# RWKV-7 block of a hybrid decoder step: inverse roots by logarithm and exponential, decay scan restarted by a maximum

## The chip, the cores and the metric

The kernel runs on one core of a Trainium2 chip. The metric is the device time of one launch in microseconds; lower is better.

## The reference, cut to what matters

The model is a two-layer decoder step for 272 prompt positions (16 learned ones and 256) and 8 running sequences of 4 tokens, 304 token columns in all, width 2048. Layer 0 mixes by causal pooling, layer 1 by RWKV-7; each is followed by a gated MLP with a causal convolution. The change is in RWKV-7 alone:

```python
decay = jnp.exp(-jnp.exp(wlog))
kk = heads(k * p['rwkv_kk'][j])
kk = kk / jnp.maximum(jnp.sqrt(jnp.sum(kk * kk, axis=-1, keepdims=True)), 1e-12)
...
def step(S, inp):                       # one token of one head
    sa = jnp.einsum('bhvk,bhk->bhv', S, a_t)
    S = S * w_t[:, :, None, :] + sa[..., None] * b_t[:, :, None, :] + v_t[..., None] * k_t[:, :, None, :]
    y = jnp.einsum('bhvk,bhk->bhv', S, r_t)
...
var = jnp.mean(jnp.square(y - mean), axis=-1, keepdims=True)
yn = (y - mean) * lax.rsqrt(var + GN_EPS)          # per head of 64, GN_EPS = 64e-5
```

There are 32 heads of 64 channels. The scan over tokens is done in chunks of 64 tokens, with running products of the decay inside a chunk.

## The kernel before, in words

Everything is kept transposed: channels on the 128 partitions, 304 tokens along the free axis. Each engine has its own hand-written program, and counting semaphores order them; within an engine the order is that of the code. A wait stands in the program of the engine that waits, so what is behind it on the same engine waits too.

Outside the rwkv pipeline the kernel is a stream of matmuls with fp32 weights that ScalarE and VectorE split into a high and a low part (L826, L1106), three matmuls for each tile (L540 to L542). The ffn loops (`in..`) hold, besides those splits, a Silu on ScalarE (L888). The norms between the layers take a root on ScalarE (`norm_root`, L831).

After the projections k, v and r comes the rwkv pipeline (`pipeline`, L377, called on each engine): 16 pairs of heads, each of 128 partitions. `iteration(t, par)` runs three pairs at once: the operands of pair t+1 (`operands`), the triangular inverses of pair t (`inverse`), the chunk chain of pair t-1 (`chain`), and the last part of the group norm of pair t-2 (`finish`). It is called for t = -1 to 17; the first three and the last three calls leave out what has no pair. t = 2 to 13 are in a hardware loop of two iterations each. Below, an iteration of full content is called a steady pair.

Each iteration has five steps, `s_` = 0 to 4, and then a closing part. In every step of a full iteration:
- TensorE does the inverse's products (L661, L672, L673) and the chain's: a row product (L686, L690), a transpose (L702), the product with the inverse (L706), the state and output products (L711 to L713).
- ScalarE takes the chain's results from PSUM (L945 RHS for L706, L951 SA for L711, L961 the output) and the inverse's (L936, L937).
- VectorE masks the inverse's products (L1251), builds what TensorE transposes (L1260), and writes the state (L1279, L1282), which waits for L712.

Between them lie the operands' lines, spread over the steps:
- **Key norm.** TensorE sums the squared keys over each head into bank 7 (L730, step 0). ScalarE takes the root from there (L974, end of step 0, signal `kkroot`). VectorE raises it to at least 1e-12 (L1227), inverts it (L1228) and multiplies the keys (L1229) in step 1, `norms`. TensorE writes bank 7 again for the decay (L734, step 1), and so waits for `kkroot`.
- **Decay.** ScalarE makes it in step 1 by a tanh and an exponential (L978, L980, signal `gates_ready`). VectorE, in step 2 (`decays`), copies the decays at the starts (the first token of each 64-token chunk of the prompt and of each running sequence) into `ZD`, puts zeros in their place, and runs one scan over 304 tokens that multiplies by DEC and adds ZD (L1221), so that the product restarts; then it takes the reciprocal (L1223).
- **Second gate.** In step 2 TensorE's L747 and ScalarE's L985 and L987; VectorE uses them in steps 3 and 4.

ScalarE's part that the change touches, in step 0 and at the end:

```python
if operands and s_ == 0:
    act.wait_ge(kksum_mm, n + 1)
    activation(TC[:, 0:TOK], bank[7][:, 0:TOK], ACT.Sqrt).then_inc(kkroot, 1)
```

**Group norm,** in the closing part: mean by TensorE (L772), centring on VectorE (L1295), squares on ScalarE (L996), their sum by TensorE (L782), then scale and epsilon on VectorE (L1304, `var_ready`), the root on ScalarE (L998, `gnroot`). TensorE waits for `var_ready` before it writes the gate into bank 7 (L800). The reciprocal (L1271), the product (L1272), the affine map on ScalarE (L969) and the last two operations on POOL are done in step 0 of the next iteration. Between L1304 and the next iteration VectorE also masks the gram products (L1315 to L1323, after TensorE's L787) and adds up the new states (L1326, L1327).

Activation tables aren't in the kernel's code: the build puts a table load (ACT_TABLE_LOAD in the profile, with the line of the activation behind it) where the loaded table doesn't have the next function.

## Time and profile before

| | |
|---|---|
| median of 3 runs | 2983.73 us (2980.21 to 2984.5) |
| profiled execution | 2979.82 us |
| its span | 2977.9 us |
| granted TensorE clock, mean | 0.972 |
| TensorE busy | 2796.0 us, 94% |
| VectorE, ScalarE, POOL busy | 60%, 48%, 16% |
| rwkv pipeline | from about 1350 to 2008 us |

The span is the time between the first and last instruction of the profiled execution; its own time is measured as for the other runs. Busy shares are averages over stages: the timelines of one iteration tell which engine waits for which. In a timeline a row has the start in us, the length, engine, line, operation, tiles and shapes; xN says that N instructions were merged; a bracket gives the idle time of that engine just before it and who ended it. Times are from the span's start.

### The profile page before, as it was taken

How to read it: one execution, taken by the hardware profiler on the slowest of the kernel's cores; microseconds unless marked ns; L12 is line 12 of the kernel's file. 1: busy time of each engine (PE TensorE's matmuls, PEld its weight loads, DVE VectorE, ACT ScalarE, POOL GpSimd, SP SyncE). 2: the span in 40 equal slices, each digit the busy share in tenths (PEclk: the TensorE clock that was granted, in tenths of full speed). 3: DMA queues.
4: the chain of work that ended last, by engine and by line, in shares of the span. 5: the costliest groups of instructions: out<-in, count | busy, mean ns of one | idle time of the engine just before them, and what ended most of it. 6: DMA issues, size and time to landing. Idle time of an engine off the chain costs nothing.

```text
span 2977.9 us, 58716 instructions
## 1 busy us (share of the span) xinstructions
PE 2796.0 (94%) x20120; PEld 2706.7 (91%) x20120; DVE 1782.2 (60%) x2745; ACT 1438.7 (48%) x2621; POOL 470.8 (16%) x851
## 2 busy tenths in 40 slices
PE   3899999999999699997999999979899999999997
PEld 2799999999999699996888888859899999999997
DVE  7656546554564876336777777734665546654654
ACT  1577435543453454334555555533477435543552
POOL 4211001110113100000222222222121001110112
PEclk7899999999999899999999999979999999999999
DMA  3554444444444444440100000005455544454444
GB/s 122 155 165 153 162 158 149 162 160 156 156 146 159 151 152 159 155 163 25 30 30 28 23 28 25 27 33 194 138 163 166 169 163 163 161 169 163 162 145 144
DMA packets 113650, 381.81 MB, mean 128 GB/s; under 512 B 12080, under 2 KB 22960, under 8 KB 113328
## 3 DMA queue, kind: packets, MB, share of 16 engines
q1 hardware_dynamic: 113584, 380.95, 38.8%
q8 instruction: 39, 0.64, 0.1%
q14 instruction: 27, 0.22, 0.0%
HBM read 368.30 MB, written 12.60 MB: 128 GB/s over the span
## 4 chain that ended last, share of the span: by engine, by line
PE 89%; DVE 6%; ACT 2%; issue 2%; POOL 0%; DMA 0%; DVEq 0%; ACTq 0%; POOLq 0%
PE bank L540 24%; PE bank L542 24%; PE bank L541 24%; PE bank L673 2%; PE bank L672 2%; PE bank L661 2%; PE bank L618 1%; PE bank L696 1%; PE bank L706 1%; DVE pext L1359 1%; PE bank L787 1%; ACT L978 1%; PE bank L777 1%; PE bank L778 1%; PE bank L711 1%
## 5 line engine op out<-in xcount | busy, mean ns | idle before, releaser
L1106 DVE TENSOR_TENSOR wlo<-raw,whi 128x1024 fp32r<-128x1024 f32 (+1 forms) x672 | 793.2, 1195 | 774.8 <-ACT whi L826 774.1
L540 PE MATMUL bank<-h_hi,whi 128*128 128x290 f32 (+1 forms) x3520 | 1060.3, 301 | 46.6 <-DVE h_lo L1132 39.3
L826 ACT ACTIVATE whi<-raw 128x1024 fp32r<-128x1024 f32 (+1 forms) x672 | 685.2, 1032 | 834.6 <-PE bank L542 813.8
L542 PE MATMUL bank<-h_hi,wlo 128*128 128x290 f32 (+1 forms) x3520 | 1058.4, 301 | 0.0
L541 PE MATMUL bank<-h_lo,whi 128*128 128x290 f32 (+1 forms) x3520 | 1057.1, 300 | 0.0
L540 PEld LDWEIGHTS bank<-h_hi,whi 128*128 128x128 f32 x3520 | 669.3, 190 | 50.5 <-issue 44.9
L541 PEld LDWEIGHTS bank<-h_lo,whi 128*128 128x128 f32 x3520 | 669.5, 190 | 0.0
L542 PEld LDWEIGHTS bank<-h_hi,wlo 128*128 128x128 f32 x3520 | 669.3, 190 | 0.0
L540 PE MATMUL bank<-act_hi,whi 128*128 128x304 f32 (+1 forms) x1376 | 410.3, 298 | 1.1 <-DVE act_lo L1191 1.1
L542 PE MATMUL bank<-act_hi,wlo 128*128 128x304 f32 (+1 forms) x1376 | 410.6, 298 | 0.0
L541 PE MATMUL bank<-act_lo,whi 128*128 128x304 f32 (+1 forms) x1376 | 410.0, 298 | 0.0
L1498 POOL COPY ulast<-uext 128x2 f32 x172 | 140.9, 819 | 1360.8 <-ACT uext L873 1360.8
L540 PEld LDWEIGHTS bank<-act_hi,whi 128*128 128x128 f32 x1376 | 258.8, 188 | 1.6 <-DVE act_lo L1191 1.6
L541 PEld LDWEIGHTS bank<-act_lo,whi 128*128 128x128 f32 x1376 | 259.0, 188 | 0.0
L542 PEld LDWEIGHTS bank<-act_hi,wlo 128*128 128x128 f32 x1376 | 258.8, 188 | 0.0
L1179 DVE SCALAR_TENSOR_TENSOR conv<-uext,fpar,conv 128x320 f32<-128x320 f32 (+1 forms) x344 | 188.1, 547 | 69.4 <-ACT conv L884 39.9
L884 ACT ACTIVATE conv<-uext,fpar 128x320 f32<-128x320 f32 (+1 forms) x172 | 111.7, 650 | 59.8 <-ACT uext L873 59.8
L673 PE MATMUL bank<-xt,t 128*128 128x128 f32 x736 | 137.5, 276 | 0.1
L661 PE MATMUL bank<-xm,lt 128*128 128x128 f32 x736 | 111.8, 284 | 9.7 <-ACT xm L1003 8.9
L672 PE MATMUL bank<-t,xt 128*128 128x128 f32 x608 | 118.2, 276 | 1.3 <-DVE t L1251 1.3
L673 PEld LDWEIGHTS bank<-xt,t 128*128 128x128 f32 x736 | 109.3, 192 | 0.3 <-DVE t L1251 0.3
L661 PEld LDWEIGHTS bank<-xm,lt 128*128 128x128 f32 x736 | 93.7, 192 | 14.1 <-ACT xm L1003 9.3
(221 smaller groups left out, 3402.6 us busy)
## 6 DMA issues: line engine op xcount, KB each, us to landing
raw<-W_all SPq DMA_DIRECT2D x648, 512.0 KB, 3.3
s0bd<-wkv_st SPq DMA_DIRECT2D x16, 512.0 KB, 3.5
raw<-W_all SPq DMA_DIRECT2D x32, 192.0 KB, 3.1
wkv_out<-sout SPq DMA_DIRECT2D x16, 288.0 KB, 2.1
l<-L_all SPq DMA_DIRECT2D x16, 256.0 KB, 2.6
x<-xT SPq DMA_DIRECT2D x4, 608.0 KB, 5.9
x_spill<-x SPq DMA_DIRECT2D x1, 2432.0 KB, 7.2
x<-x_spill SPq DMA_DIRECT2D x1, 2432.0 KB, 8.5
```

The source lines that it names most:

```text
L540: mm_(acc, wh, xh, start=first, stop=False)
L541: mm_(acc, wh, xl, start=False, stop=False)
L542: return mm_(acc, wl, xh, start=False, stop=last)
L618: mm = mm_(bank[2 * q + i][:, 0:TOK], RAW[q][:, w], pdiff_all[:, k, :], start=c == 0, stop=c == 3)
L661: mm = mm_(bank[2 + z][:, cols(i)], LT[:, c, :], XM[:, c, :], start=True, stop=True)
L672: mm_(bank[4 + z][:, cols(i)], XT[par][:, c, :], T1[:, c, :], start=True, stop=True)
L673: mm = mm_(bank[4 + z][:, cols(2 + i)], T1[:, c, :], XT[par][:, c, :], start=True, stop=True)
L826: activation(WHI[q][:, 0:n], RAW[q][:, 0:n], ACT.Copy).then_inc(whi_ready, 1)
L884: activation(conv[i][:, 0:w], uext[i][:, 0:w], ACT.Identity, bias=fpar[:, ds(col), 3], scale=fpar[:, ds(col), 0])\
L1106: tt(WLO[q][:, 0:n], RAW[q][:, 0:n], WHI[q][:, 0:n].bitcast(f32), ALU.subtract).then_inc(wlo_ready, 1)
L1179: ins = stt(conv[i][:, 0:w], uext[i][:, tap:tap + w], fpar[:, ds(col), tap], conv[i][:, 0:w], ALU.mult, ALU.add)
L1498: nc.gpsimd.tensor_copy(ulast[:, ds(col), 0:2], uext[i][:, p:p + 2].rearrange("p (o b) -> p o b", o=1))
```

## The change

The key norm: VectorE raises the sum of squares in bank 7 to at least 1e-24 and writes it to TC (`root_floor`, step 0, signal `kkmax_ready`). ScalarE takes the logarithm of 65536 times that, and then the exponential of -0.5 times it, with a bias that cancels the factor; TC then holds the inverse root. VectorE's maximum and reciprocal in step 1 go. TensorE's L734 waits for `kkmax_ready` instead of `kkroot`.

The group norm: ScalarE takes the logarithm of the variance plus epsilon straight from bank 7, once TensorE's sum is there (this now signals `var_ready`), and the exponential of -0.5 times it. VectorE's L1304 and the reciprocal L1271 go.

The decay scan: at each token the state is the maximum of the former state and ZD, times the decay. ZD is a constant row, zero and at the starts one, written once by POOL before the pipeline. VectorE's copies and fills at the starts go.

The rest is bookkeeping: the numbers of step signals in an iteration, and two waits of VectorE on itself that move from `norms` and `decays` to the head of `b_rows`.

```diff
@@ -55,8 +57,10 @@
 GN_EPS = 64e-5
 LORA = 96
-RSTEPS = 10
+RSTEPS = 7
 DECAY_SCALE = -float(np.exp(-0.5))
+NORM_FLOOR = 1e-24
+LN_SCALE = 65536.0
 
 
@@ -317,6 +321,7 @@
      var_mm, var_ready, gnroot, scaled, affine, out_ready, wkv_stored) = [sem(n) for n in RSEMS]
     xset_ready = [sem(f"xset_ready{z}") for z in range(2)]
+    kkmax_ready = sem("kkmax_ready")
 
     LV = 5
@@ -729,7 +734,7 @@
                         mm_(bank[7][:, 0:TOK], bones, TB[:, 0:TOK], start=True, stop=True).then_inc(kksum_mm, 1)
                     if operands and s_ == 1:
-                        pe.wait_ge(kkroot, n + 1)
+                        pe.wait_ge(kkmax_ready, n + 1)
                         pe.wait_ge(l2_loaded[m], (8 * n + 16) if m == 0 else (8 * n + 8))
                         mm_(bank[7][:, 0:TOK], L2[m][:, 0:128], hidden[:, 0, :], start=True, stop=True).then_inc(z_mm, 1)
@@ -970,8 +975,11 @@
                         act.wait_ge(out_ready, t - 1)
                     if operands and s_ == 0:
-                        act.wait_ge(kksum_mm, n + 1)
-                        activation(TC[:, 0:TOK], bank[7][:, 0:TOK], ACT.Sqrt).then_inc(kkroot, 1)
+                        act.wait_ge(kkmax_ready, n + 1)
+                        steps.done(activation(TC[:, 0:TOK], TC[:, 0:TOK], ACT.Ln, scale=LN_SCALE))
+                        steps.wait()
+                        activation(TC[:, 0:TOK], TC[:, 0:TOK], ACT.Exp, scale=-0.5, bias=0.5 * math.log(LN_SCALE))\
+                            .then_inc(kkroot, 1)
                     if operands and s_ == 1:
 
@@ -994,8 +1002,10 @@
                     act.wait_ge(centered, j + 1)
                     activation(SQ, YY[m], ACT.Square).then_inc(ycsq_ready, 1)
+                    act.wait_ge(var_mm, j + 1)
+                    activation(SD, bank[7][:, 0:TOK], ACT.Ln, scale=1.0 / HS, bias=GN_EPS).then_inc(var_ready, 1)
                     act.wait_ge(var_ready, j + 1)
-                    activation(SD, SD, ACT.Sqrt).then_inc(gnroot, 1)
+                    activation(SD, SD, ACT.Exp, scale=-0.5).then_inc(gnroot, 1)
                 if operands:
                     act.wait_ge(gate_mm, n + 1)
@@ -1050,7 +1060,7 @@
                 elif name == "o":
                     act.wait_ge(chunk_clear, 1)
-                    pipeline(iteration, act.Fori, steps, 2)
+                    pipeline(iteration, act.Fori, steps, 3)
                     split_rows("o", lambda k, i: r_all[:, k, :], end("v"))
 
@@ -1207,28 +1217,24 @@
                 lev = lambda l, k: con("lev")[:, 128 * l:128 * l + 128].rearrange("p (o w) -> p o w", o=1).broadcast_to([128, k, 128])
 
+                def root_floor():
+                    vec.wait_ge(kksum_mm, n + 1)
+                    ts(TC[:, T], bank[7][:, T], NORM_FLOOR, None, ALU.max).then_inc(kkmax_ready, 1)
+
                 def decays():
 
                     vec.wait_ge(gates_ready, n + 1)
-                    for z, d in zip(starts(ZD), starts(DEC)):
-                        ins = copy(z, d)
-                    link(ins)
-                    for d in starts(DEC):
-                        ins = nc.vector.memset(d, 0.0)
-                    link(ins)
                     if later(n):
                         vec.wait_ge(pend_ready, n)
-                    link(nc.vector.tensor_tensor_scan(PPT[:, T], DEC[:, T], ZD, 0.0, ALU.mult, ALU.add))
-
-                    nc.vector.reciprocal(PIN[:, T], PPT[:, T])
+                    link(nc.vector.tensor_tensor_scan(PPT[:, T], ZD, DEC[:, T], 0.0, ALU.max, ALU.mult))
+                    steps.done(nc.vector.reciprocal(PIN[:, T], PPT[:, T]))
 
                 def norms():
                     vec.wait_ge(kkroot, n + 1)
-                    link(ts(TC[:, T], TC[:, T], 1e-12, None, ALU.max))
-                    link(nc.vector.reciprocal(TC[:, T], TC[:, T]))
-                    stt(NKK[:, T], k_all[:, n, :], kk_neg[:, ds(n)], TC[:, T], ALU.mult, ALU.mult)
+                    steps.done(stt(NKK[:, T], k_all[:, n, :], kk_neg[:, ds(n)], TC[:, T], ALU.mult, ALU.mult))
 
                 def b_rows():
+                    steps.wait()
                     vec.wait_ge(kp_ready, n + 1)
                     tt(KP[:, T], KP[:, T], k_all[:, n, :], ALU.mult)
@@ -1241,7 +1247,7 @@
                     stt(TB[:, T], r_all[:, n, :], par("rk", n), KP[:, T], ALU.mult, ALU.mult).then_inc(rkk_ready, 1)
 
-                steps_n = {1: norms, 2: decays, 3: b_rows, 4: k_rows}
+                steps_n = {0: root_floor, 1: norms, 2: decays, 3: b_rows, 4: k_rows}
                 for s_ in range(LV):
                     tail = s_ < TAIL_LV
@@ -1268,7 +1274,6 @@
                     if finish and s_ == 0:
                         vec.wait_ge(gnroot, t - 1)
-                        link(nc.vector.reciprocal(SD, SD))
                         tt(YY[par_], YY[par_], SD, ALU.mult).then_inc(scaled, 1)
                     if operands and s_ in steps_n:
@@ -1299,9 +1304,6 @@
                         ins = copy(TK[m][i][:, 4, :], bank[5][:, 128 * i:128 * i + 128])
                     ins.then_inc(tok_vec, 1)
-                if chain:
-                    vec.wait_ge(var_mm, j + 1)
-                    ts(SD, bank[7][:, T], 1.0 / HS, GN_EPS, ALU.mult, ALU.add).then_inc(var_ready, 1)
                 if operands:
 
@@ -1530,8 +1532,11 @@
             pool.wait_ge(h_ready, H_BEFORE["o"])
             pool.wait_ge(shift_stored, 16)
-            for t in (*BD, ZD):
+            for t in BD:
                 nc.gpsimd.memset(t, 0.0)
+            pool_link(nc.gpsimd.memset(ZD, 0.0))
+            for z in (ZD[:, 0:PROMPT:C], ZD[:, PROMPT:TOK:TSAMPLE]):
+                nc.gpsimd.memset(z, 1.0)
             pool.wait_ge(unit_used, end("v"))
             for t in (r_all[:, :, 0:ROW0], *[b[:, TOK:] for b in (TA, PIN, KP)]):
```

## Rows read from the trace of the kernel before

**Rows 1.** Part 1 of the page: busy time of each engine.

```profile
...
PE 2796.0 (94%) x20120; PEld 2706.7 (91%) x20120; DVE 1782.2 (60%) x2745; ACT 1438.7 (48%) x2621; POOL 470.8 (16%) x851
...
```

**Rows 2.** Groups by line, ScalarE, whole span: busy us, mean ns.

```profile
...
L826 ACT ACT_TABLE_LOAD x30 | 38.5, 1283 | 0.6
L888 ACT ACT_TABLE_LOAD x30 | 38.5, 1283 | 0.6
...
L978 ACT ACT_TABLE_LOAD x16 | 20.5, 1283 | 0.3
...
```

**Rows 3.** Timeline of ScalarE in one pair: start, us, what, [idle before].

```profile
...
1711.71 0.63 ACT L969 ACTIVATE yy<-yy,par 128x304 f32<-128x304 f32 x1
1712.25 0.41 ACT L974 ACTIVATE tc<-bank 128x304 f32<-128x304 f32 x1
...
1713.71 0.28 ACT L945 ACTIVATE rhs<-bank 128x128 f32<-128x128 f32 x1 [0.76 <-PE bank L702]
...
1716.78 0.22 ACT L961 ACTIVATE yy<-bank 128x64 f32<-128x64 f32 x1
1717.03 1.28 ACT L978 ACT_TABLE_LOAD   x1
1718.32 0.52 ACT L978 ACTIVATE decay<-bank,w_half 128x304 f32<-128x304 f32 x1
1718.87 0.46 ACT L980 ACTIVATE decay<-decay 128x304 f32<-128x304 f32 x1
...
1719.52 0.26 ACT L945 ACTIVATE rhs<-bank 128x128 f32<-128x128 f32 x1
...
1736.88 1.28 ACT L998 ACT_TABLE_LOAD   x1
...
1742.60 0.66 ACT L1003 ACTIVATE xm<-bank 128x256 f32<-128x256 f32 x2 [3.90 <-PE bank L804]
...
```

**Rows 4.** Timeline of TensorE in the same pair.

```profile
...
1714.18 0.39 PE L673 MATMUL bank<-xt,t 128*128 128x128 f32 x2
1714.40 0.39 PE L706 MATMUL bank<-rhs,xt 128*128 128x128 f32 x2
...
1719.06 0.39 PE L673 MATMUL bank<-xt,t 128*128 128x128 f32 x2
1719.83 0.49 PE L706 MATMUL bank<-rhs,xt 128*128 128x128 f32 x2 [0.39 <-ACT rhs L945]
1720.16 0.39 PE L672 MATMUL bank<-t,xt 128*128 128x128 f32 x2
...
1739.77 0.68 PE L800 MATMUL bank<-hidden,l 128*128 128x304 f32 x2
...
```

**Rows 5.** Timeline of VectorE in the same pair.

```profile
...
1711.08 0.35 DVE L1279 TENSOR_SCALAR ss<-bank,pprod 128x128 f32<-128x128 f32 x1 [0.49 <-PE bank L712]
...
1716.72 0.35 DVE L1282 SCALAR_TENSOR_TENSOR ss<-bank,pprod,sp 128x128 f32<-128x128 f32 x1 [0.18 <-PE bank L712]
...
1720.63 2.05 DVE L1223 RECIPROCAL pinv<-ppt 128x304 f32<-128x304 f32 x1
1722.75 0.35 DVE L1282 SCALAR_TENSOR_TENSOR ss<-bank,pprod,sp 128x128 f32<-128x128 f32 x1
...
1739.07 0.69 DVE L1315 TENSOR_TENSOR lt<-bank,con 128x512 f32<-128x512 f32 x1 [0.86 <-PE bank L787]
...
```

**Rows 6.** Timeline of TensorE in the second and third iteration.

```profile
...
1379.56 0.78 PE L734 MATMUL bank<-hidden,l 128*128 128x304 f32 x2 [1.08 <-ACT tc L974]
...
1410.11 0.78 PE L734 MATMUL bank<-hidden,l 128*128 128x304 f32 x2 [0.70 <-ACT tc L974]
...
```

**Rows 7.** Timeline of VectorE in the last two iterations.

```profile
...
1962.54 0.48 DVE L1304 TENSOR_SCALAR ysd<-bank 128x304 f32<-128x304 f32 x1 [3.52 <-PE bank L782]
...
2000.68 0.67 DVE L1326 TENSOR_TENSOR sout<-bank,s0bd 64x512 f32<-64x512 f32 x1
...
2004.45 0.47 DVE L1272 TENSOR_TENSOR yy<-yy,ysd 128x304 f32<-128x304 f32 x1
```

More of the change, by code:

```diff
@@ L23 @@
+import math
 import numpy as np
```

## Prediction

> **What bounds the kernel now.** I read part 1 of the page first: TensorE is busy 94% of the span [rows 1], so what stands beside its work is worth nothing and only what makes it wait counts. The lines that the diff touches lie in the rwkv pipeline, so I went to the timelines of one steady pair (from 1705 to 1743 us; the others repeat it) and looked, for each touched instruction, at what its engine waits for behind it.
>
> ScalarE [rows 3]: in step 0 it normalizes (L969), takes the key root at 1712.25 and then waits 0.76 us for a TensorE transpose before the RHS copy L945. In step 2 it loads an activation table for 1.28 us at 1717.03, runs L978 and L980, and its RHS copy comes at 1719.52, so late that TensorE stands still 0.39 us before L706 [rows 4]. At the end of the pair a second table load starts at 1736.88, ahead of the wait of its own activation, and ScalarE then has 3.90 us with nothing to do.
>
> VectorE [rows 5]: after the group norm's reciprocal it waits 0.49 us for TensorE, after the key norm's 0.18, and the decay's reciprocal of 2.05 us ends at 1722.68, when L1282, which needs TensorE's L712 anyway, starts at 1722.75. Before L1315 it waits 0.86 us for the grams. So TensorE and its exchange with ScalarE set the pace in steps 0 to 4, and VectorE has room at every place from which the change takes work.
>
> **The change, part by part.** There are 16 pairs; iterations 2 to 14 (13 of them) have everything.
>
> *VectorE loses* in each pair the reciprocal of the group norm (2.05), that of the key norm (2.05), the maximum before it, two copies and two fills of five and eight starts, and the variance line L1304 (0.47); it gains a maximum from PSUM in step 0. For the latter the nearest row is L1304, 0.48 [rows 7]; it falls into the two idle us that the reciprocal leaves before 1711.08. All that goes was followed by a wait for TensorE [rows 5], so in a steady pair I cost it at nothing. The cover is TensorE's own matmul stream; should that become shorter, these would be gains. The scan with maximum and product is not on any row; as a scan over 304 columns it has the same length, and if it took up to twice as long the reciprocal behind it would still end no later than now, for the copies and fills (about 0.45) are gone and, as shown below, its input comes earlier against TensorE.
>
> *ScalarE, group norm.* Now a logarithm from PSUM and an exponential take the place of one root. The first waits for TensorE's variance sum. TensorE waits for the logarithm before L800 at 1739.77 [rows 4]: the load ends at 1738.16, the logarithm takes 0.41 (L974, also from PSUM) and ends about 1738.6, over 1 us early. Even with another 1.28 us load behind it, ScalarE is free at 1740.4 and its next work is at 1742.60. Nothing on the path.
>
> *ScalarE, key norm.* This is where the sum is decided. Which table holds what is not to be read directly. But the rows show how the build places loads: in 30 iterations of the ffn loops a load stands before L826, a plain copy, and another before L888, the Silu of the same iteration [rows 2]. A placer that looked ahead would have taken for the copy the table with Silu. It takes a table for the activation in hand and does not ask what follows. So I take that the logarithm fetches its own table, that the exponential behind it does not find itself there and fetches the one with exponential and tanh, and that L978 then needs none (now it has one in each of the 16 pairs [rows 2], and L980 behind it has none). Four loads a pair instead of two.
>
> Step 0, in the times of rows 3: L969 ends 1712.34; load to 1713.65; logarithm 0.46 (as L980, SBUF to SBUF) to 1714.12; load to 1715.43; exponential to 1715.90. In step 2 the RHS copy begins 0.19 after L980 ends; so here at 1716.09 and it ends 1716.35. L706, which needs it, would have started at 1714.40 [rows 4] and starts at 1716.40: TensorE waits **2.0 us**. A matmul pair after a stall takes 0.33 to the next instead of 0.22 [rows 4]: 2.1.
>
> Step 2 gives some back: no load before L978, the RHS copy is there in time, L706 follows L673 at 1719.06 after 0.22, at 1719.28, and the next at 1719.50 instead of 1720.16: **-0.66**. VectorE's decay part, one load earlier against TensorE, ends 0.2 us before L1282 can start. Net per steady pair 2.10 - 0.66 = +1.44; times 13: **+18.7**.
>
> The Trainium skill, page ScalarE: Activation LUTs, section What ACT_TABLE_LOAD costs, has each switch at about 2.66 us, 1283 ns of load and a drain. By it the two loads in step 0 would cost 2.7 us more a pair, an estimate of some +35 over the run. The trace agrees with the 1.28 and shows no drain of that size: the load begins 0.03 us after the last activation ends and the next begins at its end [rows 3].
>
> *TensorE, kkroot to kkmax_ready.* L734 now waits for VectorE's maximum. In steady pairs it did not wait. In the second and third iteration it waited 1.08 and 0.70 us for the root [rows 6]; these go. Second iteration: two loads before and after, TensorE 1.08 earlier, take -1.0. Third: it had a load before the root already, so only one more (1.31); the RHS copy is then 1.0 us later, TensorE, which would be 0.70 earlier, loses 0.7 net, and step 2 gives 0.65: +0.1. First iteration: all latency, loads unchanged in number, 0. Together **-0.9**; bounds 0 and -2.
>
> *The end of the pipeline* is latency bound. Next to last iteration: the copies of the state no longer stand behind L1304, which began 1962.54 on L782 [rows 7]; they start when the group before L782 is done, about 0.55 (L782 is as long as L800) plus 0.40 earlier: **-0.95**. Last: variance at 2000.29 (0.39 ahead of L1326 [rows 7]); logarithm to 2000.70, load to 2001.98, exponential to 2002.44, then L1272 at 2002.5 instead of 2004.45 [rows 7]: **-1.95**, and the output projection starts that much sooner.
>
> Elsewhere: the root of the next norm (L831) finds a foreign table and loads one, ahead of its wait for VectorE, as at L998: 0. POOL's extra fills run long before the pipeline: 0.
>
> Sum: 18.7 - 0.9 - 0.95 - 1.95 = **+14.9 us**. The profiled execution took 2979.82 (span 2977.9); it becomes 2994.7. The median of the three runs, 2983.73, is 3.9 above it, so my number on the median is **2998.6**.
>
> **Rivals.**
> *A, logarithm and exponential find one table.* The Trainium skill, same page, section Table sets: the hidden batching unit, says that one set has both and that a logarithm followed by an exponential needs one load. No row here shows that. As a mechanism of this kernel: loads stay two a pair, before the first logarithm and before L978. Step 0 gets only 0.54 more ScalarE work (0.46 and 0.04 and hand-offs) against the 0.76 wait of rows 3: zero. The steady pair stays as it is; left are second iteration -1.4, third -0.7, end -0.95 and -2.55: -5.6, so 2974.2, or 2978.1 on the median. The point that decides is how many loads stand before the key root. For it: nothing in the rows excludes a table that has both, and the 30 loads only tell of a copy and Silu. Against: a placer without look-ahead [rows 2] would have to hit on that table when it takes one for the logarithm alone. This is the one that is not slower. 14 in 100.
> *B, all of logarithm, exponential and tanh in one table,* no loads in the pipeline: the 0.66 of step 2 comes on top, 14 times, -9.2: about 2969. Nothing speaks for it but that nothing excludes it. 3 in 100.
> *C, the table that the exponential brings lacks tanh,* five loads a pair. Step 2 stays as now and gives nothing back: 13 x 2.1 = 27.3, third iteration +0.7, second -1.0, end -2.9: +24.1, about 3008. Against it: L980's exponential runs behind L978's tanh without a load, so one table has both, and a placer without look-ahead took it for a tanh; whether it takes the same for an exponential is open. 8 in 100.
> The forecast has 72; 3 are left for what I don't see, most of it a wait that costs more.
>
> **How the numbers follow.** A measurement of this kernel can tell some 0.2% (6 us) from no change. Slower: forecast, C and most of the rest, 0.82. Same: most of A (its -5.6 lies just inside), 0.10. Faster: the remainder of A, and B, 0.08. The forecast's own range: a pair may cost 0.9 to 1.8 (the stall of 2.0 has hand-offs of 0.05 to 0.3 in it, the return 0.4 to 0.8), the ends 0 to -5, the median wanders by 2: 2990 to 3006. With C on top 3009; A and B are left out, less than 2 in 10.
>
> **What would show it.** Right: table loads before both the logarithm and the exponential of the key norm, 16 each, before both of the group norm, none at the tanh; idle of TensorE before L706 of step 1, on ScalarE's RHS copy, near 2 us; none in step 2; a steady pair 1.4 us longer; VectorE's busy time some 70 us less with nothing to show for it. Wrong: a single load ahead of the two (A), or TensorE's idle before L706 under 1 us. If VectorE proves late somewhere that I called covered, the pair would be shorter than I say even with four loads.

## The result, and the profile after

The changed kernel takes 2999.85 us (median of 5 runs, 2998.13 to 3000.93) against 2983.73 before (five runs of it on the same chip, 2980.21 to 2984.5). The ratio is 1.0057, interval 1.0045 to 1.0069: slower by half a per cent, beyond the 0.2% that can be told from no change. The forecast was 2998.6, range 2990 to 3009. The profiled execution took 2998.97 us, its span is 2997.2, 19.3 more than before.

Part 1 of the page of the changed kernel, to be read beside [rows 1]:

```profile
...
PE 2797.6 (93%) x20120; PEld 2709.2 (90%) x20120; DVE 1707.1 (57%) x2633; ACT 1494.9 (50%) x2685; POOL 480.7 (16%) x853
...
```

VectorE is 75 us less busy, ScalarE 56 more, TensorE as busy as before. ScalarE has 64 instructions more: 32 activations, and 32 table loads of 1.28 us, which are 41 of its 56 us. The groups of ScalarE over the whole span (busy us, mean ns of one, idle before), beside [rows 2]:

```profile
...
L979 ACT ACT_TABLE_LOAD x16 | 20.5, 1283 | 0.3
L981 ACT ACT_TABLE_LOAD x16 | 20.5, 1283 | 0.3
L1006 ACT ACT_TABLE_LOAD x16 | 20.5, 1283 | 0.3
L1008 ACT ACT_TABLE_LOAD x16 | 20.5, 1283 | 0.3
...
```

There are 16 loads before each logarithm (L979 key norm, L1006 group norm) and 16 before each exponential (L981, L1008), and no group with a load at the tanh, now L986. So it is four loads a pair instead of two. The timeline of ScalarE through one steady pair (start, us, what, idle before), beside [rows 3]:

```profile
...
1726.88 0.63 ACT L974 ACTIVATE yy<-yy,par 128x304 f32<-128x304 f32 x1
1727.53 1.28 ACT L979 ACT_TABLE_LOAD   x1
1728.83 0.46 ACT L979 ACTIVATE tc<-tc 128x304 f32<-128x304 f32 x1
1729.30 1.28 ACT L981 ACT_TABLE_LOAD   x1
1730.59 0.46 ACT L981 ACTIVATE tc<-tc 128x304 f32<-128x304 f32 x1
...
1731.25 0.26 ACT L950 ACTIVATE rhs<-bank 128x128 f32<-128x128 f32 x1
...
1734.19 0.51 ACT L986 ACTIVATE decay<-bank,w_half 128x304 f32<-128x304 f32 x1
...
1735.84 0.28 ACT L950 ACTIVATE rhs<-bank 128x128 f32<-128x128 f32 x1 [0.35 <-PE bank L707]
...
1753.48 1.28 ACT L1006 ACT_TABLE_LOAD   x1
1754.78 0.42 ACT L1006 ACTIVATE ysd<-bank 128x304 f32<-128x304 f32 x1
1755.22 1.28 ACT L1008 ACT_TABLE_LOAD   x1
1756.51 0.46 ACT L1008 ACTIVATE ysd<-ysd 128x304 f32<-128x304 f32 x1
1759.20 0.66 ACT L1013 ACTIVATE xm<-bank 128x256 f32<-128x256 f32 x2 [2.23 <-PE bank L809]
...
```

The key norm's two loads and two activations run without a gap from the end of L974 to 1731.05, and the RHS copy L950 starts at 1731.25. In step 2 the tanh (L986) follows L966 with no load between, and the next L950 waits for TensorE (0.35 us on L707) and not the other way round. In the closing part the two group norm loads and activations end at 1756.97 and ScalarE then waits 2.23 us. TensorE in the same pair, beside [rows 4]:

```profile
...
1727.91 0.68 PE L739 MATMUL bank<-hidden,l 128*128 128x304 f32 x2
...
1731.56 0.49 PE L711 MATMUL bank<-rhs,xt 128*128 128x128 f32 x2 [1.97 <-ACT rhs L950]
...
1736.31 0.39 PE L678 MATMUL bank<-xt,t 128*128 128x128 f32 x2
1736.54 0.39 PE L711 MATMUL bank<-rhs,xt 128*128 128x128 f32 x2
...
1756.36 0.68 PE L805 MATMUL bank<-hidden,l 128*128 128x304 f32 x2
...
```

L711 (the old L706) has 1.97 us of idle time before it in step 1, and what ended it is ScalarE's RHS copy; in step 2, at 1736.54, it follows L678 at once. L805 (the old L800) at 1756.36 starts over a microsecond after the logarithm ended at 1755.20. VectorE, beside [rows 5]:

```profile
...
1723.58 0.47 DVE L1222 TENSOR_SCALAR tc<-bank 128x304 f32<-128x304 f32 x1
1726.25 0.35 DVE L1284 TENSOR_SCALAR ss<-bank,pprod 128x128 f32<-128x128 f32 x1 [2.20 <-PE bank L717]
...
1731.24 0.53 DVE L1234 SCALAR_TENSOR_TENSOR nkk<-k_all,kk_neg,tc 128x304 f32<-128x304 f32 x1 [2.57 <-ACT tc L981]
1736.21 0.78 DVE L1229 TENSOR_TENSOR_SCAN ppt<-restart,decay 128x304 f32<-128x304 f32 x1
1737.02 2.05 DVE L1230 RECIPROCAL pinv<-ppt 128x304 f32<-128x304 f32 x1
1739.36 0.35 DVE L1287 SCALAR_TENSOR_TENSOR ss<-bank,pprod,sp 128x128 f32<-128x128 f32 x1 [0.28 <-PE bank L717]
...
```

The new maximum (L1222) takes 0.47 us; behind it VectorE waits 2.20 us. L1234 waits 2.57 us for the exponential. The scan takes 0.78 (0.79 in the kernel before) and the decay's reciprocal ends at 1739.07, 0.28 before L1287 gets what it waits for. VectorE waits longer than before at the places of the removed work, and TensorE's stream did not become shorter by it.

**Where the 19.3 us are.** I cut both traces at the start of the group norm's squares (L996, now L1004), which run once in each of iterations 1 to 16. The cut points are read from the timelines; the differences of the two columns add up to the difference of the spans.

| stretch | before | after | difference |
|---|---|---|---|
| start of the span to start of the pipeline | 1350.66 | 1352.23 | +1.57 |
| to the first mark (iterations -1 to 1) | 83.04 | 81.98 | -1.06 |
| 10 steady pairs without what follows, each | 37.83 | 39.26 | +1.43 each |
| 3 steady pairs (the 2nd to 4th between marks), each | 37.83 | 40.81 | +2.98 each |
| iteration 15 | 33.61 | 33.60 | 0 |
| iteration 16 | 36.53 | 34.31 | -2.22 |
| last mark to the end | 982.31 | 980.03 | -2.28 |

The start of the pipeline is ScalarE's L926 (now L931) in the first iteration. The steady pair is 1.43 longer, as forecast (1.44). Three pairs are longer by another 1.55 each. In these the granted TensorE clock is lower for a while: the windows of the changed kernel in steps of 2 us, from one such pair (window, length, busy us and count of each engine, clock, DMA share, GB/s):

```profile
...
1530.00:1532.00 2.00, 0.20 (x2) 0.01 (x1) 0.16 (x1) 1.99 (x4) 0.14 (x1) 1.00 0.00 0
1532.00:1534.00 2.00, 1.83 (x14) 1.84 (x15) 0.38 (x1) 1.35 (x6) 0.00 (x0) 0.85 0.00 0
1534.00:1536.00 2.00, 2.00 (x11) 2.00 (x11) 0.35 (x1) 1.07 (x5) 0.00 (x0) 0.50 0.00 0
1536.00:1538.00 2.00, 2.00 (x16) 2.00 (x16) 0.82 (x3) 1.03 (x3) 0.00 (x0) 0.79 0.00 0
...
```

TensorE is busy 0.20 of the 2 us from 1530 (the wait before L711) and 1.83 of the next 2. From about 1533.5 the granted clock is down, 0.50 in the window from 1534, which is the 1.2 GHz level instead of 2.4; from 1537 it is full again. Over a whole pair of this kind it is 0.96 instead of 1.00. The same wait stands in the other ten pairs; the clock falls in three.

TensorE's L739 and L711 in the third iteration, beside [rows 6]:

```profile
...
1409.67 0.68 PE L739 MATMUL bank<-hidden,l 128*128 128x304 f32 x2
...
1412.79 0.49 PE L711 MATMUL bank<-rhs,xt 128*128 128x128 f32 x2 [1.44 <-ACT rhs L950]
...
```

L739 (the old L734) no longer waits, here or in the second iteration. In the third, the idle time of 0.70 is gone, and 1.44 stands before L711 instead. VectorE in the last iteration, beside [rows 7]:

```profile
...
2024.30 0.51 DVE L1277 TENSOR_TENSOR yy<-yy,ysd 128x304 f32<-128x304 f32 x1 [1.31 <-ACT ysd L1008]
```

L1277 (the old L1272) starts 7.13 us after the last mark at 2017.17; before it was 8.86 (mark 1995.59).

The 2.22 us of iteration 16 lie at its start, in TensorE's timeline. Before (the chain's first row product L686, its L706, and L686 of the next step):

```profile
...
1964.69 0.46 PE L686 MATMUL bank<-stk,tok_v 128*128 128x128 f32 x2 [2.25 <-issue]
...
1966.38 0.80 PE L706 MATMUL bank<-rhs,xt 128*128 128x128 f32 x2 [0.37 <-ACT rhs L945]
...
1969.40 0.80 PE L686 MATMUL bank<-stk,tok_v 128*128 128x128 f32 x2 [0.32 <-ACT yy L961]
...
```

After (the same three, now L691, L711, L691):

```profile
...
1987.47 0.46 PE L691 MATMUL bank<-stk,tok_v 128*128 128x128 f32 x2 [1.24 <-ACT ysd L1006]
...
1989.01 0.49 PE L711 MATMUL bank<-rhs,xt 128*128 128x128 f32 x2 [0.37 <-ACT rhs L950]
...
1991.06 0.79 PE L691 MATMUL bank<-stk,tok_v 128*128 128x128 f32 x2 [0.31 <-ACT yy L966]
...
```

The idle time ahead of the first product is 1.24 instead of 2.25: 1.01 less. From it to the next step it is 3.59 us instead of 4.71: 1.12 less. This part is the clock: before, the granted clock is 0.50 in the window 1966 to 1968, in which L706 takes 0.80; after, it is 1.00 in the window 1987 to 1989 and 0.95 in the next, L711 takes 0.49, and the clock is at 0.50 only from 1991 on. Together 2.13.

### The profile page after: what moved, and what is told of

Same layout as the page of the kernel before. It is cut to its first block, busy times and chain, and to the rows that moved or that the text cites. A ratio compares the mean times of both kernels' runs of the same rounds, so it can differ in the third digit from the quotient of the medians.

```text
span 2997.2 us, 58648 instructions
## 1 busy us (share of the span) xinstructions
PE 2797.6 (93%) x20120; PEld 2709.2 (90%) x20120; DVE 1707.1 (57%) x2633; ACT 1494.9 (50%) x2685; POOL 480.7 (16%) x853
## 4 chain that ended last, share of the span: by engine, by line
PE 89%; DVE 5%; ACT 3%; issue 2%; POOL 0%; DMA 0%; DVEq 0%; ACTq 0%; POOLq 0%
PE bank L545 24%; PE bank L547 24%; PE bank L546 24%; PE bank L678 2%; PE bank L677 2%; PE bank L666 2%; PE bank L623 1%; PE bank L701 1%; PE bank L711 1%; DVE pext L1361 1%; PE bank L792 1%; ACT L979 1%; PE bank L783 1%; PE bank L782 1%; PE bank L716 1%
## 5 line engine op out<-in xcount | busy, mean ns | idle before, releaser
L831 ACT ACTIVATE whi<-raw 128x1024 fp32r<-128x1024 f32 (+1 forms) x672 | 685.5, 1032 | 836.6 <-PE bank L547 817.0
L678 PE MATMUL bank<-xt,t 128*128 128x128 f32 x736 | 138.3, 277 | 0.1
L666 PE MATMUL bank<-xm,lt 128*128 128x128 f32 x736 | 114.5, 288 | 10.3 <-ACT xm L1013 8.9
L678 PEld LDWEIGHTS bank<-xt,t 128*128 128x128 f32 x736 | 110.0, 193 | 0.3 <-DVE t L1257 0.3
L666 PEld LDWEIGHTS bank<-xm,lt 128*128 128x128 f32 x736 | 96.0, 196 | 14.9 <-ACT xm L1013 9.3
```

Source lines behind the costliest of these rows:

```text
L666: mm = mm_(bank[2 + z][:, cols(i)], LT[:, c, :], XM[:, c, :], start=True, stop=True)
L678: mm = mm_(bank[4 + z][:, cols(2 + i)], T1[:, c, :], XT[par][:, c, :], start=True, stop=True)
L831: activation(WHI[q][:, 0:n], RAW[q][:, 0:n], ACT.Copy).then_inc(whi_ready, 1)
```

## The experiments

Eight kernels ran, in two groups, each timed against the kernel before on its own chip (2982.46 us for 1, 2, 3a and 3b, 2982.83 for 4 to 7). Theory 1 in the expectations is the forecast; the steady pair is the distance of two marks as in the table above. Every steady pair came within 0.15 us of what was expected. The totals did not: those of 1 to 5 came 0.6 to 3.6 us below the ranges expected for them (about 1 us of it because the kernel before is that much faster on these chips), that of 6 0.2 above, that of 7 2.2 above.

**1. One table for logarithm and exponential.** The rival A, made: the set that has both is named ahead of the first logarithm, so that the build's own choice doesn't arise. In the key norm it is named only in the first iterations; in a steady pair the group norm's load serves both. Against the changed kernel (the cut has the group norm's line first):

```diff
                     activation(SQ, YY[m], ACT.Square).then_inc(ycsq_ready, 1)
+                    nc.scalar.preload_act_table_set("natural_log_exp_and_others")
                     act.wait_ge(var_mm, j + 1)
...
                     if operands and s_ == 0:
+                        if t < 2 if isinstance(t, int) else False:
+                            nc.scalar.preload_act_table_set("natural_log_exp_and_others")
                         act.wait_ge(kkmax_ready, n + 1)
```

> The changed kernel, but ScalarE is told to load one table that has both logarithm and exponential, ahead of the group norm's logarithm (and of the key norm's in the first three iterations). Theory 1 (the cost is the two table loads ahead of the key norm's exponential, through the RHS copy that TensorE's L711 waits for): two loads a pair as in the kernel before, no idle before L711 in step 1, 0.4 us idle before it in step 2, steady pair 37.8 us, all in all 2976 to 2981 us: at or a little under the kernel before (2983.7), since the gains at the end of the pipeline stay. Theory 2 (the cost lies in the logarithm and exponential themselves, or in the group norm's path through ScalarE to var_ready): the pair stays above 38.5 and the total above 2990. Theory 3 (TensorE's clock falls in a few pairs because of the 2 us wait): no pair longer than its neighbours by 1.5 us here.

Measured: 2972.39 us (2969.68 to 2974.75), ratio 0.9969 [0.9957, 0.9981]: 10 us below the kernel before, and 27 below the changed kernel's median (taken on another chip), with the same activations. The loads of ScalarE in this kernel (L988 is the tanh, L1007 stands ahead of the group norm's logarithm):

```profile
...
L988 ACT ACT_TABLE_LOAD x16 | 20.5, 1283 | 0.3
L1007 ACT ACT_TABLE_LOAD x16 | 20.5, 1283 | 0.3
...
L979 ACT ACT_TABLE_LOAD x3 | 3.8, 1283 | 0.1
...
```

Timeline of TensorE in one steady pair, L739 and the products with the RHS in steps 1 and 2:

```profile
...
1709.66 0.68 PE L739 MATMUL bank<-hidden,l 128*128 128x304 f32 x2
...
1711.17 0.39 PE L711 MATMUL bank<-rhs,xt 128*128 128x128 f32 x2
...
1716.60 0.49 PE L711 MATMUL bank<-rhs,xt 128*128 128x128 f32 x2 [0.39 <-ACT rhs L950]
...
```

Two loads a pair, at the places of before. The 1.97 us before L711 in step 1 are gone, the 0.39 in step 2 are back. The steady pair is 37.68, so the two extra loads of the key norm, less the one saved at the tanh, cost 39.26 - 37.68 = 1.58. The pair is shorter than I had expected by 0.15; experiment 5 says where from. 13 times 0.15 is 2 us; the total is 3.6 us below the range.

**2. No table load in a steady pair.** Both logarithms become a tanh, which needs no load beside the exponential (as L980 behind L978 in the kernel before), and the exponential's bias changes with it. The inverse roots are left out, so its outputs are not those of the model; apart from the loads, the engines do the same number of instructions of the same shapes.

```diff
-                        steps.done(activation(TC[:, 0:TOK], TC[:, 0:TOK], ACT.Ln, scale=LN_SCALE))
+                        steps.done(activation(TC[:, 0:TOK], TC[:, 0:TOK], ACT.Tanh, scale=0.01))
...
-                        activation(TC[:, 0:TOK], TC[:, 0:TOK], ACT.Exp, scale=-0.5, bias=0.5 * math.log(LN_SCALE))\
+                        activation(TC[:, 0:TOK], TC[:, 0:TOK], ACT.Exp, scale=-0.5, bias=-2.3)\
...
-                    activation(SD, bank[7][:, 0:TOK], ACT.Ln, scale=1.0 / HS, bias=GN_EPS).then_inc(var_ready, 1)
+                    activation(SD, bank[7][:, 0:TOK], ACT.Tanh, scale=1.0 / HS, bias=GN_EPS).then_inc(var_ready, 1)
```

> The changed kernel with tanh in place of both logarithms, so that all functions of the pipeline lie in one table; the inverse roots are not computed. Theory 1: no table load in a steady pair, so also the 0.39 us idle of TensorE before its product with RHS in step 2 goes; steady pair 37.1 to 37.2 us, all in all 2966 to 2971. Theory 2: the pair stays above 38.5, as the number of activations is the same as in the changed kernel.

Measured: 2962.39 us (2962.07 to 2964.55), ratio 0.9936 [0.9921, 0.9952]. The steady pair is 37.03. Two neighbours are 37.62 and 37.87: one stretch of lower clock (0.50 from about 1535 to 1538.5) just ahead of the mark between them. No idle time is printed before L711 in any step of a steady pair. From here to the changed kernel, the loads alone are worth 39.26 - 37.03 = 2.23 us a pair, and from here to experiment 1 0.65: that kernel has two loads more, of which the group norm's stands ahead of a wait and the tanh's on the path (the forecast had 0.66 for it). What VectorE lost is the same in all three, so the slower time is the loads' doing.

**3. Each norm alone.** Experiment 3a leaves the group norm as it was before, with the key norm and the scan changed; 3b leaves the key norm as before, with the group norm and the scan changed. Against the changed kernel, 3a:

```diff
-                    act.wait_ge(var_mm, j + 1)
-                    activation(SD, bank[7][:, 0:TOK], ACT.Ln, scale=1.0 / HS, bias=GN_EPS).then_inc(var_ready, 1)
                     act.wait_ge(var_ready, j + 1)
-                    activation(SD, SD, ACT.Exp, scale=-0.5).then_inc(gnroot, 1)
+                    activation(SD, SD, ACT.Sqrt).then_inc(gnroot, 1)
...
                         vec.wait_ge(gnroot, t - 1)
+                        link(nc.vector.reciprocal(SD, SD))
...
+                if chain:
+                    vec.wait_ge(var_mm, j + 1)
+                    ts(SD, bank[7][:, T], 1.0 / HS, GN_EPS, ALU.mult, ALU.add).then_inc(var_ready, 1)
```

> The changed kernel with the group norm of the kernel before (scale and epsilon on VectorE, root on ScalarE, reciprocal on VectorE); key norm and scan as changed. Three loads a pair, two of them still ahead of the key norm's exponential. Theory 1: steady pair 39.2 to 39.3 as in the changed kernel, the gains at the end of the pipeline gone, all in all 3002 to 3005. Theory 2 (the group norm's path through ScalarE and its loads carry the cost): pair 37.8 to 38.3, all in all 2982 to 2990.

Measured for 3a: 3001.16 us (3000.28 to 3004.11), ratio 1.0067 [1.0051, 1.0082]. Steady pair 39.26, and the same three pairs of 40.81. The last mark to the end is 981.53 against 980.03, iteration 16 is 36.0 against 34.31, and TensorE's idle at its start 2.25 as before the change: what the group norm's change gives is at the end of the pipeline, 3.2 us by these marks, some 0.7 of it lower clock in iteration 16 (1.3 on the medians, which are of different chips), and nothing in a pair.

3b, against the changed kernel:

```diff
-                        act.wait_ge(kkmax_ready, n + 1)
-                        steps.done(activation(TC[:, 0:TOK], TC[:, 0:TOK], ACT.Ln, scale=LN_SCALE))
-                        steps.wait()
-                        activation(TC[:, 0:TOK], TC[:, 0:TOK], ACT.Exp, scale=-0.5, bias=0.5 * math.log(LN_SCALE))\
-                            .then_inc(kkroot, 1)
+                        act.wait_ge(kksum_mm, n + 1)
+                        activation(TC[:, 0:TOK], bank[7][:, 0:TOK], ACT.Sqrt).then_inc(kkroot, 1)
...
                     vec.wait_ge(kkroot, n + 1)
+                    link(ts(TC[:, T], TC[:, T], 1e-12, None, ALU.max))
+                    link(nc.vector.reciprocal(TC[:, T], TC[:, T]))
```

> The changed kernel with the key norm of the kernel before (root on ScalarE from PSUM, maximum and reciprocal on VectorE, TensorE waits for kkroot); group norm and scan as changed. The group norm's exponential leaves a table without the root, so there is one load ahead of the root in step 0 and one before the tanh in step 2. Theory 1: the root is ready at 1714.1 in the times of the kernel before, where TensorE stood ready for its decay product at 1712.8; it waits 1.3 us there and little before the RHS product; steady pair 39.0 to 39.3, all in all 2995 to 3000. Theory 2 (only the loads of the key norm's logarithm and exponential cost): pair 37.8 to 38.2, all in all 2980 to 2986.

Measured for 3b: 2993.82 us (2993.57 to 2994.38), ratio 1.0040 [1.0024, 1.0055]. Steady pair 39.24, none of the 13 with lower clock. In a steady pair of 3b ScalarE does the key root as (its timeline)

```profile
...
1722.39 1.28 ACT L979 ACT_TABLE_LOAD   x1
1723.68 0.42 ACT L979 ACTIVATE tc<-bank 128x304 f32<-128x304 f32 x1
...
```

and TensorE (its timeline) does

```profile
...
1724.24 0.77 PE L739 MATMUL bank<-hidden,l 128*128 128x304 f32 x2 [1.30 <-ACT tc L979]
...
1731.28 0.49 PE L711 MATMUL bank<-rhs,xt 128*128 128x128 f32 x2 [0.39 <-ACT rhs L950]
...
```

With the group norm on an exponential the table of the root is gone when the key root comes, and it fetches it: 1.28 us in step 0, on which TensorE's decay product L739 now waits 1.30. The group norm's change, which I costed at nothing, costs 1.42 a pair when it is alone, and the key norm's costs 1.43 alone; together they cost 1.43. The costs of the two don't add up: each alone is the price of a step 0 that doesn't find its table, once through TensorE's decay product and once through the RHS copy, and with both changed only the second is left.

**4. The scan alone.** Against the kernel before (left out of the cut: the constant row, written by POOL, and VectorE's two waits on itself that move, both as in the change):

```diff
-                    for z, d in zip(starts(ZD), starts(DEC)):
-                        ins = copy(z, d)
-                    link(ins)
-                    for d in starts(DEC):
-                        ins = nc.vector.memset(d, 0.0)
-                    link(ins)
...
-                    link(nc.vector.tensor_tensor_scan(PPT[:, T], DEC[:, T], ZD, 0.0, ALU.mult, ALU.add))
+                    link(nc.vector.tensor_tensor_scan(PPT[:, T], ZD, DEC[:, T], 0.0, ALU.max, ALU.mult))
```

> The kernel before with the change's decay scan alone (constant restart row, no copies and fills at the starts); both norms as before. Theory 1 (VectorE's work was covered in a steady pair): pair 37.82 us, the second iteration 0.4 us shorter, total within 1 us of the kernel before, 2982 to 2984. Rival (VectorE's reciprocal before the state update was on the path): pair 37.4 us, total 2976 to 2979.

Measured: 2981.41 us (2979.46 to 2985.41), ratio 1.0001 [0.9991, 1.001], steady pair 37.82. The four small instructions a pair on VectorE stood beside TensorE's work, as costed, and the new scan costs no more than the old.

**5. Only the release of TensorE moved.** The scan as in 4, and in the key norm only the floor: VectorE writes the maximum from PSUM to SBUF, TensorE's decay product waits for that, ScalarE's root reads SBUF and VectorE's reciprocal stays. The group norm is as before. Against the kernel before (without the scan's lines):

```diff
-                        pe.wait_ge(kkroot, n + 1)
+                        pe.wait_ge(kkmax_ready, n + 1)
...
-                        act.wait_ge(kksum_mm, n + 1)
-                        activation(TC[:, 0:TOK], bank[7][:, 0:TOK], ACT.Sqrt).then_inc(kkroot, 1)
+                        act.wait_ge(kkmax_ready, n + 1)
+                        activation(TC[:, 0:TOK], TC[:, 0:TOK], ACT.Sqrt).then_inc(kkroot, 1)
...
+                def root_floor():
+                    vec.wait_ge(kksum_mm, n + 1)
+                    ts(TC[:, T], bank[7][:, T], NORM_FLOOR, None, ALU.max).then_inc(kkmax_ready, 1)
...
-                    link(ts(TC[:, T], TC[:, T], 1e-12, None, ALU.max))
                     link(nc.vector.reciprocal(TC[:, T], TC[:, T]))
```

> The scan as changed, and in the key norm only the step that lets TensorE go: VectorE writes the floored sum from bank 7 to SBUF and TensorE's decay product waits for that; ScalarE takes the root from SBUF and VectorE the reciprocal as before; group norm as before. The comparison of pair lengths (37.82 before, 37.68 with one table for both functions) says that the root held up TensorE's decay product a little in each pair. Theory: pair 37.68 us, the first iterations 1.5 to 2.5 us shorter, total 2977 to 2980. Rival (the 0.15 us came from the shorter VectorE work): pair 37.82, total 2981 to 2983.

Measured: 2974.49 us (2972.66 to 2977.22), ratio 0.9973 [0.9963, 0.9982], steady pair 37.68, the same as in experiment 1. This kernel still has both norms' reciprocals on VectorE, experiment 1 has neither, and both have two loads a pair at the same places; so the reciprocals are worth nothing in a steady pair. The 0.15 a pair come from `kkroot` to `kkmax_ready`, and TensorE's timeline has them all in one place. Before (the product ahead of L734, L734, and the transpose behind it):

```profile
...
1712.07 0.83 PE L661 MATMUL bank<-xm,lt 128*128 128x128 f32 x6
1712.79 0.77 PE L734 MATMUL bank<-hidden,l 128*128 128x304 f32 x2
1713.40 0.27 PE L702 MATMUL bank<-con,rt 128*128 128x128 f32 x1
...
```

In this experiment (the same three, now L666, L739, L707):

```profile
...
1711.13 0.83 PE L666 MATMUL bank<-xm,lt 128*128 128x128 f32 x6
1711.80 0.68 PE L739 MATMUL bank<-hidden,l 128*128 128x304 f32 x2
1712.31 0.27 PE L707 MATMUL bank<-con,rt 128*128 128x128 f32 x1
...
```

From L661 to L702 it is 1.33 us before and 1.18 here, 0.15 less. ScalarE's root ends at 1712.66 [rows 3] and L734 starts at 1712.79, 0.05 later behind L661 than here, and takes 0.77 instead of 0.68. In experiment 4, which waits for `kkroot`, it takes 0.77 too. No idle time is printed before L734, so I had read it as not waiting; the longer product shows the short gap.

**6. TensorE kept busy in the wait.** Eight products of 128 columns, which nobody reads, stand in step 1 ahead of L711, to see whether the three long pairs come from the idle time. Against the changed kernel:

```diff
                         update_products(s_, 0)
+                    if operands and inverse and chain and s_ == 1:
+                        for _ in range(8):
+                            mm_(bank[7][:, TOK:TOK + 128], ident, XT[m][:, 1, :], start=True, stop=True)
```

> The changed kernel with eight idle products of 128x128 (into free columns of bank 7, read by nobody) put in TensorE's program in step 1, right where it waits about 2 us for the RHS copy in a steady pair. Theory 3 (the clock falls in three pairs because TensorE stood still): the granted clock stays full in all pairs, the three pairs of 40.81 us become 39.3, all others stay at 39.2 to 39.4, total 2994 to 2997. Rival (the clock falls for a cause outside the wait): three pairs of about 40.8 us remain and the total stays at 2999 to 3001.

Measured: 2997.20 us (2993.32 to 2998.14), ratio 1.0048 [1.0033, 1.0064]. The product with the RHS in step 1, in TensorE's timeline of a steady pair:

```profile
...
1726.64 0.49 PE L711 MATMUL bank<-rhs,xt 128*128 128x128 f32 x2 [0.18 <-ACT rhs L953]
...
```

Its idle is 0.18 instead of 1.97, and it is released by ScalarE as before. The steady pair is 39.26, unchanged, which is what a pace set by ScalarE means: TensorE can do eight products in the wait at no cost. The three pairs of 40.81 are gone. The first two pairs are 39.94 and 40.10, with one stretch of lower clock (about 1467 to 1470.5) just ahead of the mark between them, so lower clock costs 1.4 us in the steady pairs instead of 4.65. But iterations 15 and 16 are 1.0 and 1.8 longer than in the changed kernel, at a lower clock, and from the first mark to the last it is 582.61 us against 582.96: filling the wait moved the lost time more than it saved it. The theory's "full in all pairs" failed. Nor does the clock need a stop to fall: in the 15 us ahead of the low stretch of this kernel, and in the 15 ahead of that of experiment 2, TensorE was busy all the time by the profile, and 3b has a wait of 1.30 in each pair and no low stretch. What decides it stays open.

**7. The table of the tanh fetched in step 1.** Experiment 1, and the load of the tanh's table named behind the RHS copy of step 1, so that it isn't in front of the tanh in step 2. Against experiment 1:

```diff
                         activation(RHS, bank[1][:, 0:128], ACT.Copy).then_inc(rhs_ready, 1)
+                    if operands and s_ == 1:
+                        nc.scalar.preload_act_table_set("exp_and_others")
```

> The kernel with one table for both functions, and the load of the table with tanh moved ahead in ScalarE's program, from just before the decay's tanh to step 1 behind the RHS copy, where ScalarE waits 0.61 us for the inverse's products. Theory: the 0.39 us idle of TensorE before its product with RHS in step 2 goes (as in the kernel without loads, 37.03), and some 0.2 us are lost before the state product in step 1, since the SA copy comes 0.7 us later; pair 37.1 to 37.4 us, total 2963 to 2969, the fastest of the kernels with right outputs. Rival (a load there only moves the wait to step 1): pair 37.6 to 37.8, total 2971 to 2974.

Measured: 2971.21 us (2969.84 to 2972.33), ratio 0.9965 [0.9951, 0.9978]. The steady pair is 37.35, as expected, but four pairs are 37.93 to 38.18, two neighbours each around one stretch of lower clock, 2.8 us in all, and the total is 2 us above the expected range; it can't be told from experiment 1. Of the 0.65 of the tanh's load it wins 0.33: the load now stands before ScalarE's other copies of step 1, where the way from L711 to the next row product takes 3.00 instead of the 2.68 of experiment 2 (both read from TensorE's timelines).

## Why the prediction was right, step by step

**VectorE's losses cost and give nothing: right.** Busy time fell by 75 us [rows 1]; the waits behind the removed work grew. Experiment 4 shows the scan at 0, and experiments 1 and 5, with the same pair of 37.68 without and with the norms' reciprocals, show these at 0.

**Four loads a pair: right, and it is what decides.** The logarithm fetched a table that has no exponential, the exponential another. The step from the copy and Silu of [rows 2] to a placer that looks only at the activation in hand gave the right count; how the build chooses is not shown beyond that. The Trainium skill, page ScalarE: Activation LUTs, section Table sets: the hidden batching unit, lets a logarithm followed by an exponential be one load. The changed kernel has two in each of 32 places, experiment 1 one: the set exists, but it had to be named. Rival A was the right account of that kernel's loads, with the set named by hand and not chosen by the build; its time came 5.7 us under rival A's 2978.1 on the median, 2 of them the 0.15 a pair below.

**The stall of 2.0 us in step 1: right.** Forecast from L969's start to L706's: 4.69 (1711.71 to 1716.40). Measured from L974 at 1726.88 to L711 at 1731.56: 4.68. The Trainium skill, page ScalarE: Activation LUTs, section What ACT_TABLE_LOAD costs, has 2.66 us for a switch. The trace doesn't bear it out: a load is 1283 ns, the next activation starts 0.01 or 0.02 after its end, and the load 0.01 to 0.02 after the activation before it. By that price the pair would have been longer by another 2.7, an estimate.

**Step 2 gives back 0.66: right.** No load at the tanh, no idle before L711; on the path of a steady pair experiments 1 and 2 differ in this load alone, and by 0.65.

**"In steady pairs it did not wait": wrong by 0.15 a pair.** L734 waited a little for `kkroot` in every pair. In the changed kernel the gain is swallowed: TensorE is at L711 0.15 earlier and waits there for ScalarE, which is why the sum of 1.44 stood. Without the stall it is a gain, 13 times 0.15 or 2 us, in experiments 1 and 5, and my 2978.1 for rival A lacked it. Experiment 5's median is 8 us below that of before, more than those 2: by its marks the first iterations give 2.2 and the last stretch 1.8. The other 2 or so go with the clock: nine of its ten runs list 0.973, and eleven of the 21 of before 0.970.

**The group norm's extra load is free: right, with the key norm changed too.** I judged the two parts one behind the other; experiment 3b shows that this holds only for the pair of them.

**Root of the next norm, L831: right.** L836 has one load more, 4 instead of 3, with the same 2.1 us of idle, a wait for VectorE, before them.

**First iterations -0.9: right** (-1.06), with 0.26 of it in the first iteration, where L739's wait is 0.64 instead of 0.89 and the forecast had 0. **End -0.95 and -1.95: right in their places.** TensorE's idle after L787 shrank by 1.01, and it is 1.23 or 1.24 in the profiles of 1, 3b, 6 and 7, which have the changed group norm, and 2.25 or 2.26 in those of 3a, 4 and 5, which haven't. The other 1.1 of iteration 16 is clock and was in no term: in 6, where the idle is 1.23 too, L711 takes 0.79 and the iteration 36.14. L1277 in the last iteration came 1.73 earlier after its mark, and 0.55 of the -2.28 lie behind it, in the part that no step of the change touches.

**Not in the sum: the clock.** Three pairs lost 1.55 each, 4.65 in all; I had taken 13 like pairs. The +1.57 ahead of the pipeline, where the work is the same, isn't shown to be the change's either: over the ten profiles that start moves between 1350.5 and 1353.0. With these and some 1.8 more than forecast off the first and the last iterations, 14.9 becomes 19.3.

On the medians the difference is 16.1, since the profiled execution of before was 3.9 below its median, as the prediction said, and that of after only 0.9 below. The 3.9 look like clock too: of the 21 runs of the kernel before beside experiments 4 to 7, the eleven with a mean granted clock of 0.970 took 2982.46 to 2985.53 us and the five with 0.972 took 2978.90 to 2980.56, and the profiled execution has 0.972.

So the mechanism and the price of a pair were right, but that the total came within 1.3 us of 2998.6 is partly luck: +4.65 and +1.57, which no term had, met -1.8 and the -3.0 between the two offsets from profile to median.

## What to carry to other kernels

Before an activation is exchanged for two of other functions, count the table loads that will stand in each step, by what the build did for the existing activations, and lay each load on ScalarE's timeline to see whether it stands ahead of the copy that TensorE waits for; here a VectorE saving of 75 us was worth nothing beside it. Where one table holds the whole sequence, name it explicitly: here that turned 16 us of loss into 10 of gain with the same activations. And test the parts alone and together, for which table one part leaves loaded decides what the other pays.

## What was not expected of the hardware

- Lower granted clock comes in single pairs of a steady loop: 40.81, 40.80, 40.81 us, then nine of 39.26 and less, the clock at 0.50 for some 3 us behind a wait of 1.97 that all thirteen pairs have. Two kernels with the same key norm (the changed one and 3a) have it in the same three pairs. In 2, 6 and 7 such stretches come with no idle time of TensorE printed in the 10 us ahead of them.
- A stop of TensorE too short to be printed as idle still leaves a mark: the two products of 304 columns take 0.77 instead of 0.68 (L734 against L739), as those of 128 take 0.49 instead of 0.39 behind a printed one.
- A scan with maximum and product takes 0.78 us for 128x304, and made no difference against the one with product and sum (ratio 1.0001).
